# First two x products interleaved with the shift and scale blocks, three u products and w_v moved in an eight-core hybrid layer

## What was changed

It sums the x products of other heads 0 and 1 chunk by chunk, in six psum banks, between the last w_ada blocks of shift1 and scale1, together with the scaling of hT; for that only eight of these sixteen blocks are taken in the norm stage (thirteen before). The other heads take eight of the remaining w_ada blocks in place of sixteen, and the last eight move to the v products. Three u products move into the last three own heads, in place of the x products that these don't have. w_v is stored in four pieces of two units in place of two pieces of four, and the ring may place a piece in any free units. To make room, TA and TI have three buffers, not four, and vt and the u results lie elsewhere.

```diff
-    w_v = din("w_v", [2, 128, 8192])
+    w_v = din("w_v", [4, 128, 4096])
...
-    nbank = [8]
+    nbank = [6]
...
+    apgi = [0]
+
+    def abank():
+        apgi[0] ^= 1
+        return psum[:, (6 + apgi[0]) * 512:(6 + apgi[0]) * 512 + 4]
...
-    for i in range(2):
-        src[("v", i)] = (w_v[i], 4, (16, 512))
+    for i in range(4):
+        src[("v", i)] = (w_v[i], 2, (8, 512))
...
-                return
+                free = [q for q in range(0, NUNIT - n + 1) if ring_free(q, n)]
+                if not free:
+                    return
+                p = free[0]
...
-        p = bank() if v < 2 else psum[:, 3584 + 4 * (v * 8 + k):3584 + 4 * (v * 8 + k) + 4]
+        p = abank() if v < 2 else psum[:, 3584 + 4 * (v * 8 + k):3584 + 4 * (v * 8 + k) + 4]
...
         norm_group(i)
-        for _ in range(1 + i % 2 if i < 6 else 1):
+        if i >= 2:
             next_mod()
     scale_oth()
-    while vk:
+    wx = [acquire("x", h) for h in range(2)]
+    xp = [bank() for _ in range(6)]
+    xdone = 0
+    while True:
+        for c in range(xdone, done[1]):
+            for h in range(2):
+                for t, (a, n_) in enumerate(((0, 512), (512, 512), (1024, 2))):
+                    T.mm([(xp[h * 3 + t][:, 0:n_], wx[h][0][:, c, :], hTo[:, c, a:a + n_], c == 0, c == 15)])
+            scale_own(c)
+        xdone = done[1]
+        if not vk:
+            break
+        next_mod()
         next_mod()
         scale_oth()
-    for c in range(16):
-        scale_own(c)
+    for h in range(2):
+        release(wx[h][1])
     nbank[0] = 7
-    pgi[0] %= 7
+    pgi[0] = 6
...
+    def oth_ev(h, ps_):
+        x = oxr[h % 2]
         for t in range(2):
-            p = bank()
-            T.mm([(p, w[:, c, :], hTo[:, c, t * 512:(t + 1) * 512], c == 0, c == 15) for c in range(16)])
-            act(oxr[:, t * 512:(t + 1) * 512], p, AF.Identity)
-        p = bank()
-        T.mm([(p[:, 0:2], w[:, c, :], hTo[:, c, 1024:1026], c == 0, c == 15) for c in range(16)])
-        release(n)
-        act(oxr[:, 1024:1025], p[:, 0:1], AF.Identity, scale=pkc("MASK", 0))
-        act(oxr[:, 1025:1026], p[:, 1:2], AF.Identity, scale=pkc("MASK", 1))
+            act(x[:, t * 512:(t + 1) * 512], ps_[t], AF.Identity)
+        for t in range(2):
+            act(x[:, 1024 + t:1025 + t], ps_[2][:, t:t + 1], AF.Identity, scale=pkc("MASK", t))
...
+    cho = at(CH, [128, 8, NOWN], BF16, "cho")
+    gu = [at(o_, [128, NOWN], F32, "gu") for o_ in (X16, X16 + 6144, R5 + 12288)]
+    o = X16 + 12288
     uxr = at(o, [128, W], F32, "uxr")
     uxc = [at(o + (1 + i) * WB, [128, W], F32, "uxc") for i in range(2)]
     o += 3 * WB
     uxb = at(SGU, [128, NOWN], BF16, "uxb")
     gow = [at(SGU + 3072 + i * 1024, [128, 4, 128], BF16, "gow") for i in range(2)]
-    TA, TI, MH = [], [], []
-    for d in range(4):
-        MH.append(at(o, [128, W], F32, "MH"))
-        TA.append(at(o + WB, [128, W], F32, "TA"))
-        TI.append(at(o + 2 * WB, [128, W], F32, "TI"))
-        o += 3 * WB
+    gb = {}
+    for nm in ("TA2", "TA1", "TI1", "MH1", "MH0", "TI2", "TA0", "TI0", "MH2", "MH3"):
+        gb[nm] = at(o, [128, W], F32, nm[0:2])
+        o += WB
+    TA = [gb[f"TA{i}"] for i in range(3)]
+    TI = [gb[f"TI{i}"] for i in range(3)]
+    MH = [gb[f"MH{i}"] for i in range(4)]
...
+    def own_u(h):
+        w, n = acquire("u", h)
+        for t in range(3):
+            p = bank()
+            T.mm([(p, w[:, c, :], hT[:, c, t * 512:(t + 1) * 512], c == 0, c == 15) for c in range(16)])
+            act(gu[h % 3][:, t * 512:(t + 1) * 512], p, AF.Gelu_apprx_tanh)
+        release(n)
...
-        return (h % 2) * 2 + d
+        u = 2 * h + d
+        return TA[u % 3], TI[u % 3], MH[u % 4]
...
-    for h in range(3):
-        oth_x(h)
-        if h < 2:
-            oth_conv(h)
-        if h == 0:
-            oth_te(0)
+    late = [(v, k) for v in (2, 3, 4) for k in range(8)]
+    oth_ev(0, xp[0:3])
+    oth_conv(0)
+    oth_ev(1, xp[3:6])
+    oth_te(0)
+    oth_conv(1)
+    oth_x(2)
     oth_pre(0)
...
-        for k in range(2 * h, 2 * h + 2):
-            mod_block(2 + k // 8, k % 8)
+        for _ in range((1, 2, 1, 1, 1, 1, 1, 0)[h]):
+            mod_block(*late.pop(0))
...
-        blocks = [(4 + k // 8, k % 8) for k in range(2 * h, 2 * h + 2)]
+        blocks = [late.pop(0) for _ in range(2)]
...
         if h + 3 < 8:
             own_x(h + 3)
+        else:
+            own_u(h - 5)
         own_out(h)
-    mod_late()
-    nbank[0] = 8
     T.dma("sp", st_d, st_t[:, :], "st", final=True)
 
     wsT = at(SGU, [128, 8, 128], BF16, "wsT")
     sgb = at(SGU + 2048, [128, 8, 128], F32, "sgb")
     T.dma("sp", sgb[:, :, :], bass.AP(sgub_d.tensor, 0, [[0, 128], [128, 8], [1, 128]]), "sgb")
     T.dma("pool", wsT[:, :, :].rearrange("p a b -> p (a b)"), sgu_wT, "wsT")
-    cho = at(CH, [128, 8, NOWN], BF16, "cho")
-    VT = X16
+    VT = R5
     vt = at(VT, [128, 12, 512], BF16, "vt")
-    gt = [at(VT + 12288 + i * 2048, [128, 512], F32, "gt") for i in range(2)]
-    gti = [0]
     for vb in range(2):
-        w, n = acquire("v", vb)
+        wv = [acquire("v", kb * 2 + vb) for kb in range(2)]
         for ci in range(12):
             p = bank()
-            T.mm([(p, hT[:, c, ci * 128:(ci + 1) * 128], w[:, c, :], c == 0, c == 15) for c in range(16)])
+            T.mm([(p, hT[:, c, ci * 128:(ci + 1) * 128], wv[c // 8][0][:, c % 8, :], c == 0, c == 15) for c in range(16)])
             act(vt[:, ci, :], p, AF.Gelu_apprx_tanh)
-        release(n)
+            if ci % 3 == 2:
+                mod_block(5, vb * 4 + ci // 3)
+        for _, n in wv:
+            release(n)
         for hh in range(4):
             h = vb * 4 + hh
-            w, n = acquire("u", h)
+            if h > 2:
+                own_u(h)
             for t in range(3):
-                p = bank()
-                T.mm([(p, w[:, c, :], hT[:, c, t * 512:(t + 1) * 512], c == 0, c == 15) for c in range(16)])
-                g = gt[gti[0] % 2]
-                gti[0] += 1
-                act(g[:, :], p, AF.Gelu_apprx_tanh)
                 pm = bank()
                 T.mm([(pm[:, k * 128:(k + 1) * 128], vt[:, t * 4 + k, hh * 128:(hh + 1) * 128], wsT[:, h, :], True, True) for k in range(4)])
                 p4 = pm.rearrange("p (k q) -> p k q", k=4)
                 tt(p4, p4, mid(sgb[:, h, :], 4), ALU.add)
-                tt(cho[:, h, t * 512:(t + 1) * 512], pm, g[:, :], ALU.mult)
-            release(n)
+                tt(cho[:, h, t * 512:(t + 1) * 512], pm, gu[h % 3][:, t * 512:(t + 1) * 512], ALU.mult)
+    mod_late()
+    nbank[0] = 8
...
-    ORD = [2, 3, 4, 5, 6, 7, 0, 1]
+    ORD = [3, 4, 5, 6, 7, 0, 1, 2]
```

More of the change, by code:

```diff
@@ L524, in emit @@
     ts(hbi[:, :], pkc("GIB", 0, 24), 0.5, None, ALU.mult)
-    oxr = at(r5 + 4096, [128, 1028], F32, "oxr")
+    oxr = [at(r5 + 4096, [128, 1028], F32, "oxr"), at(X16, [128, 1028], F32, "oxr")]
     oxc = [at(r5 + 8224 + i * 4096, [128, 1024], F32, "oxc") for i in range(2)]
@@ L536, in conv @@
             stt(dst, xr[:, lo + k:lo + k + n], pkc(wname, h * 4 + k), dst, ALU.mult, ALU.add)
-    memset(oxr[:, 1024:1028], 0.0)
+    for b in oxr:
+        memset(b[:, 1024:1028], 0.0)
     def oth_x(h):
         w, n = acquire("x", h)
-        for t in range(2):
-            p = bank()
-            T.mm([(p, w[:, c, :], hTo[:, c, t * 512:(t + 1) * 512], c == 0, c == 15) for c in range(16)])
-            act(oxr[:, t * 512:(t + 1) * 512], p, AF.Identity)
-        p = bank()
-        T.mm([(p[:, 0:2], w[:, c, :], hTo[:, c, 1024:1026], c == 0, c == 15) for c in range(16)])
-        release(n)
-        act(oxr[:, 1024:1025], p[:, 0:1], AF.Identity, scale=pkc("MASK", 0))
-        act(oxr[:, 1025:1026], p[:, 1:2], AF.Identity, scale=pkc("MASK", 1))
+        ps_ = [bank() for _ in range(3)]
+        for t, (a, n_) in enumerate(((0, 512), (512, 512), (1024, 2))):
+            T.mm([(ps_[t][:, 0:n_], w[:, c, :], hTo[:, c, a:a + n_], c == 0, c == 15) for c in range(16)])
+        release(n)
+        oth_ev(h, ps_)
+    def oth_ev(h, ps_):
+        x = oxr[h % 2]
+        for t in range(2):
+            act(x[:, t * 512:(t + 1) * 512], ps_[t], AF.Identity)
+        for t in range(2):
+            act(x[:, 1024 + t:1025 + t], ps_[2][:, t:t + 1], AF.Identity, scale=pkc("MASK", t))
     def oth_conv(h):
-        ts(both[:, 2 * h:2 * h + 2], rev(oxr[:, 1:3]), 1.0, None, ALU.mult)
-        conv(oxc[h % 2][:, :], oxr, 0, 1024, "CONVWO", h)
+        x = oxr[h % 2]
+        ts(both[:, 2 * h:2 * h + 2], rev(x[:, 1:3]), 1.0, None, ALU.mult)
+        conv(oxc[h % 2][:, :], x, 0, 1024, "CONVWO", h)
         ts(oxb[:, :], oxc[h % 2][:, :], 1.0, None, ALU.mult)
@@ L585, in emit @@
     WB = 6208
-    o = X16
+    cho = at(CH, [128, 8, NOWN], BF16, "cho")
+    gu = [at(o_, [128, NOWN], F32, "gu") for o_ in (X16, X16 + 6144, R5 + 12288)]
+    o = X16 + 12288
     uxr = at(o, [128, W], F32, "uxr")
@@ L645, in st_ @@
     def st_(h, d):
-        return (h % 2) * 2 + d
```

(29 more changed lines are left out.)

## The computation

```python
def _layer(x, cond, h0, n_chunks, p):
    shift1, scale1, gate1, shift2, scale2, gate2 = _modulation(cond, p['w_ada'], p['b_ada'])
    h = _rmsnorm(x, p['norm1_g']) * (1.0 + scale1) + shift1
    proj = h @ p['w_in']                     # columns: y | x | u | v, 1024 each
    y_rg, x_rg = proj[..., :D_RG], proj[..., D_RG:2 * D_RG]
    uv = jax.nn.gelu(proj[..., 2 * D_RG:])
    xc = _centred_dwconv(x_rg, p['conv_w'], p['conv_b'])
    hf, hf_last = _rglru_dir(xc, h0[:, 0], ..., reverse=False)   # gates, then a linear scan
    hb, hb_last = _rglru_dir(xc, h0[:, 1], ..., reverse=True)
    rg_out = jax.nn.gelu(y_rg) * (hf + hb)
    ch_out = _chunk_sgu(uv[..., :D_CH], uv[..., D_CH:], p['sgu_w'], p['sgu_b'], n_chunks)
    mix = jnp.concatenate([rg_out, ch_out], axis=-1) @ p['w_out']
    x = x + gate1 * mix
    h2 = _rmsnorm(x, p['norm2_g']) * (1.0 + scale2) + shift2
    return x + gate2 * (jnp.square(jax.nn.relu(h2 @ p['w_ff1'])) @ p['w_ff2'])
```

## Baseline

| | before |
|---|---|
| time, median of 3 (range) | 2290.52 us (2290.33 to 2290.89) |
| the profiled execution, its own time | 2289.07 us |
| its span, slowest core | 2287.5 us (all cores 2262.2 to 2287.5) |
| TensorE, VectorE, ScalarE busy | 2104.6, 833.2, 576.2 us |
| 0 to 172 us (load stage) | TensorE 102.79 us busy, granted clock 0.84, DMA share 0.99, 228 GB/s |
| 172 to 345 us (other heads) | TensorE 128.70, VectorE 104.96, ScalarE 121.75; clock 0.72, DMA share 0.80 |
| 345 to 555 us (own heads) | TensorE 192.90, VectorE 189.49, ScalarE 170.21; clock 0.93, DMA share 0.69 |
| 555 to 745 us (v, u, mixing) | TensorE 173.28; clock 0.96, DMA share 0.46 |
| 745 to 2287.5 us (projection, feed-forward) | TensorE 1506.91; clock 0.99 |
| software queue (the weights) | 224.15 MB, 56.5% of 16 engines' span |
| hardware queue (x, results) | 59.48 MB, 7.6% of 16 engines' span |

### Profiler output for the unedited kernel

One profiled execution on the slowest core, in us unless ns is written; L12 is line 12 of the kernel. 1 busy time (PEld: TensorE's weight loads), 2 busy tenths in 40 slices (PEclk: granted clock), 3 DMA queues, 4 the chain that ended last, 5 costly groups with the idle time before them and its releaser, 6 DMA issues.

```text
span 2287.5 us, 33099 instructions; the slowest of 8 cores (2262.2 to 2287.5 us)
## 1 busy us (share of the span) xinstructions
PE 2104.6 (92%) x13264; PEld 1225.8 (54%) x13264; DVE 833.2 (36%) x1142; ACT 576.2 (25%) x851; POOL 129.2 (6%) x241
## 2 busy tenths in 40 slices
PE   6565879995999999999999999999999999999995
PEld 5452434442444555566656665655565656666663
DVE  2353857999122456532111222223421111222224
ACT  2237766887111121111000111101111000111100
POOL 0000110001000000000000000000000000000000
PEclk9787767998999999999999999999999999999997
DMA  9994997667722867555555555555985555555552
GB/s 237 222 224 81 156 157 123 116 107 124 196 38 56 206 121 176 107 95 109 95 108 95 109 95 109 95 109 112 227 177 96 108 97 107 97 107 96 107 93 111
DMA packets 50117, 285.73 MB, mean 125 GB/s; under 512 B 5808, under 2 KB 6960, under 8 KB 23856
## 3 DMA queue, kind: packets, MB, share of 16 engines
q0 software_dynamic: 34128, 224.15, 56.5%
q1 hardware_dynamic: 15840, 59.48, 7.6%
HBM read 488.85 MB, written 18.89 MB: 222 GB/s over the span
## 4 chain that ended last, share of the span: by engine, by line
PE 80%; DMA 7%; DVE 6%; ACT 4%; issue 3%; DVEq 0%; ACTq 0%; SPq 0%; POOLq 0%
PE ps L154 80%; DMA w_ada<-w_ada 2%; DMA w_x<-w_x 1%; DMA xso<-x_oth 1%; DVE xA L317 1%; ACT hT L303 1%; DMA xso<-x_own 1%; DVE oxc L317 1%; DVE xB L317 1%; ACT sq L303 1%; DMA w_v<-w_v 1%; DVE h2T L313 1%; ACT MH L303 1%; ACT L303 1%; DVE rs L327 0%
## 5 line engine op out<-in xcount | busy, mean ns | idle before, releaser
L154 PE MATMUL ps<-h2T,w_ff 128*128 128x512 bf16 (+1 forms) x4096 | 667.7, 326 | 1.4 <-DVE ps L308 1.4
L154 PE MATMUL ps<-aT,w_ff 128*128 128x512 bf16 (+1 forms) x4096 | 666.3, 326 | 0.0
L154 PEld LDWEIGHTS ps<-h2T,w_ff 128*128 128x128 bf16 x4096 | 401.1, 98 | 267.9 <-issue 3.6
L154 PEld LDWEIGHTS ps<-aT,w_ff 128*128 128x128 bf16 x4096 | 400.8, 98 | 264.8
L303 ACT ACTIVATE aT<-ps 128x512 bf16<-128x512 f32 (+1 forms) x256 | 125.0, 491 | 875.7 <-DVE ps L308 875.5
L308 DVE TENSOR_SCALAR ps<-ps 128x512 f32<-128x512 f32 (+1 forms) x256 | 144.0, 565 | 474.5 <-PE ps L154 474.5
L317 DVE SCALAR_TENSOR_TENSOR xA<-ps,modT,xA 128x512 f32<-128x512 f32 (+1 forms) x160 | 98.7, 617 | 533.7 <-PE ps L154 533.7
L173 POOL DMA_DIRECT2D w_ff<-w_ff x128 | 67.8, 530 | 1275.5 <-PE ps L154 1252.0
L303 ACT ACTIVATE sq<-xA 128x512 f32<-128x512 f32 x90 | 47.1, 523 | 343.6 <-DVE xA L317 343.6
L154 PE MATMUL ps<-sqo,ones 128*128 128x256 f32 (+1 forms) x352 | 90.0, 418 | 34.1 <-ACT sqo L303 34.0
L154 PE MATMUL ps<-hT,w_x 128*128 128x512 bf16 x384 | 95.9, 414 | 10.4 <-ACT TA L303 7.4
(11 more groups left out here) (107 smaller groups left out, 1346.0 us busy)
## 6 DMA issues: line engine op xcount, KB each, us to landing
w_ff<-w_ff POOLq DMA_DIRECT2D x128, 1024.0 KB, 8.0
w_ada<-w_ada POOLq DMA_DIRECT2D x48, 1024.0 KB, 17.2
w_out<-w_out POOLq DMA_DIRECT2D x16, 1024.0 KB, 9.5
xso<-x_own SPq DMA_DIRECT2D x6, 2048.0 KB, 18.4
y_own<-xA SPq DMA_DIRECT2D x32, 384.0 KB, 5.1
xso<-x_oth SPq DMA_DIRECT2D x4, 2048.0 KB, 24.6
w_x<-w_x POOLq DMA_DIRECT2D x16, 512.0 KB, 16.0
xA<-x_res SPq DMA_DIRECT2D x16, 384.0 KB, 18.2
```

The costliest lines, as they stand in the source:

```text
L154: ins = E.matmul(m[0], lhsT=m[1], rhs=m[2], start=m[3], stop=m[4])
```

## Expected

Transfers, not TensorE, were taken to fill the load stage, and VectorE the own heads. Gains of 29 + 5 + 11 = 45 us, less a few for spoiled overlaps, gave 2249 us, range 2230 to 2269.

## Measured

Change in run time: -0.92%.

| | before | changed |
|---|---|---|
| time, median | 2290.25 us (20 runs, lowest 2286.09) | 2269.01 us (20 runs, lowest 2261.72) |
| ratio | | 0.9908, 95% interval 0.9883 to 0.9933 |
| measured again with the experiments | 2281.51 us | 2268.10 us, ratio 0.9941 (0.9923 to 0.9959) |
| cores 4 to 7, span in the profile | 2262.2 to 2287.5 us | 2254.8 to 2263.9 us |

The kernel is faster by 0.6 to 0.9%, a third to a half of what was forecast.

A forecast was written before the change was run, and what follows sets the result against it.

The forecast's parts named there:

- The load stage: Up to the second gate round: both x products and the hT scalings lie under the loads, so it comes 29 us sooner.
- That charge: In the load stage: two added w_x tiles lengthen the loads by about 5 us, subtracted within the 29 us.
- this risk: Load stage: held-back w_ada blocks starve the transfers, the last eight land nearly 50 us later, time about 2300 us; slower 0.04.
- The other heads: Second gate round to first own y: eight blocks fewer free waits for transfers, 5 us of about 9 counted as gain.
- The last own heads: Three u products fill idle TensorE there: heads grow by about 27 us, the 16.72 us wait for w_v goes.
- The v and u stage: After the own heads: 31 us of u products leave, eight w_ada blocks cost 6.5 us, a w_v wait about 3.
- a wait for the second w_v pair: In the v products: the second pair, now behind one u product instead of four, costs a wait of about 3 us.
- 31 + 16.7 - 27: Last own heads and u stage: u products moved out, plus w_v wait gone, less growth of the heads, given as 20.5 us.

## Review

### Why the prediction was half right

The forecast was 2249 us, 41 us off; the change took 13 to 21 us off, and 2269 is at the very edge of the range. The direction and most of the places were right, the sum was not. The main cause of the measured gain is that work was taken out of full stretches, eight w_ada blocks out of the other heads, where the transfers were 0.94 busy, and three u products out of the full u stage into idle time of TensorE. Either of the two moves is enough for it: with the blocks alone put back the kernel took 2265.8 us, with the u products alone put back 2266.4 us, with both put back 2282.6 us, as long as before (2281.5). The main cause of the missing part is the load stage, where w_ada transfers were issued late; with two blocks multiplied ahead of the first chunk products the kernel took 2259.3 us instead of 2268.1.

- **The load stage: 29 us forecast, 2 to 4 us measured.** The second gate round began at 219.0 us in the median, before at 221.0, and with this stage alone put back at 223.0. The forecast let the two x products and the scalings lie under the loads and charged 5 us, for two more w_x tiles. That charge is the step that failed: the last block was multiplied 23.5 us later (171.0 to 194.5 us in the medians). What the step was to gain came for the most part, 25.5 of the 34.5 us: from the last block to the first gate round it took 14.2 us instead of 32.0, and from there to the second 10.3 instead of 18.0. The charge took the transfers as saturated whatever the order. They go on only as ring units come free, and a unit comes free when TensorE has multiplied its block. In the changed order the x products of eight chunks stood ahead of two landed blocks, from 143 to 153 us on one core, and the transfers of that core were idle for 11.6 of the 20 us from 140 to 160. With two blocks multiplied first the gap was gone (share 0.97) and the last block came at 183.5 us, 11.0 of the 23.5 us sooner. The other 12.5 us, the two tiles among them, are not divided by any run.
- **The forecast named this risk and priced it wrongly**: eight blocks in series, 50 us, time about 2300. Measured were 23.5 us: from 160 us on the transfers were full again (share 1.02 on one core), so that one gap was lost and not a wait per block.
- **A second bound stands close behind.** The 29 us of hT scalings on ScalarE started, in every version, only when the norm had ended. With thirteen blocks taken early again, the transfers had no gap, but the norm stage ended at 162.5 us instead of 139.1, the scalings ran from 167.8 to 196.6 us on one core, and the time was 2266.0 us, the same within about 2 us. Only the version that ended the norm early and kept the transfers busy gained, 8.8 us.
- **The other heads: 5 us forecast, 14 us measured** (133.3 to 119.5 us from the second gate round to the first own y). The 9 us of waits for transfers that the forecast counted were there, 8.6 us in the median core, and went to nothing. The step that failed here is that it counted waits alone. TensorE was busy for 114.1 us of this stretch before and for 94.6 after. About 8 of these 19.5 us are the eight blocks, at 1 us each, which the forecast didn't book as a gain here; the rest goes with the granted clock, 0.73 in this stretch before and 0.86 after. Against it stand waits for VectorE and ScalarE, which grew from 10.8 to 24.7 us, more than the 4 us that the forecast left for them.
- **The last own heads: nearly right.** They and the w_v wait were to cost 10 us net; it was 11.6 us (208.7 to 220.3). That the own heads are bound by VectorE, 55.3 of 57 us busy, and give nothing, held.
- **The v and u stage: 21.5 us forecast, 14.2 us measured** (172.9 to 158.7). Eight blocks there were priced at their 6.5 us of TensorE; they cost 14.1 us, as the run without them shows: TensorE was busy for 150.5 us with them and 141.3 without, and idle for 8.2 us and 3.3. The idle time is waits (3.67 us for one block, 3.17 for w_u, 1.5 and less for VectorE on one core). The busy time is the blocks and the clock after the waits: a product of 48 matmuls that takes 10.3 us took 12.7 and 13.0 us right behind such a wait. At a granted clock of 1.00 its matmuls of 512 columns started 216 ns apart; behind the wait of 3.67 us the clock was 0.50, the level of 1.2 GHz, ten starts lay 427 ns apart, and then it rose to 1.00 within the product. The Trainium skill, "TensorE: Matmul & The Clock Gate", section "Wait — 56ns, not 53.3ns?", has 215.7 ns for the warm array and 426.7 ns for the cold one; the trace agrees with both. The 3 us that the forecast put on a wait for the second w_v pair did not come, and its 31 + 16.7 - 27 is 20.7, not 20.5, which changes nothing.
- **The parts don't add.** Each of the two moves undone alone costs nothing; undone together they cost 14.4 us. The u products cover the waits that the blocks bring into the v stage: with the u products there the blocks cost 6.2 us (180.1 to 186.3), without them 14.1 us (144.6 to 158.7). What remains open is why the version with both put back isn't faster than the kernel before, since it keeps the new load stage and w_v in four pieces. Its profile shows what stands against the 14.6 us wait for w_v that it saves (median core): 7.0 us of waits for the second w_v pair, a late weight tile of the own gates on five cores, and 24.5 us of waits for transfers in the other heads, where the kernel before had 8.6. Its transfers lay idle from 140 to 160 us (share 0.32 to 0.47 on its eight cores, 1.01 to 1.02 before) and were 0.91 busy in the other heads, which leaves little room to make that up. That this is the reason is argued, not shown: no run closed the gap with the blocks back, and none put w_v back into two pieces, the free choice of ring units, or the fourth TA and TI buffer.

### What to carry to other kernels

When weights stream through a ring of buffers whose units are freed by the engine that uses them, put the small operations that free a unit ahead of the long ones that don't need it, and look at the transfers' share in the stretch where the order changes: a gap there comes back as a late last block (here 11 us of it for a gap of about 12). When work is taken out of a stretch, count its own time and the clock as well as the waits that it causes. Before moving work into the idle time of an engine, ask in both stretches what else that work was covering; undo two moved parts one at a time and together, since each may hide the other's cost. And take a lead from the median of the cores, not from the slowest one, whose lateness may belong to that execution.

### What the runs showed of the hardware

The cost of the transfers that cast from float32 to bfloat16 fits their source bytes. In the profile of before, the software queue, which casts, moved 224.15 MB of bfloat16 in 56.5% of 2287.5 us, 173 GB/s, and the hardware queue 59.48 MB without a cast in 7.6%, 342 GB/s; twice 173 is 346. So by this estimate a w_ada block of 1 MB costs about as much transfer time as a 2 MB tile of x, about 6 us, and the transfers were full (share 1.02) at only 166 to 170 GB/s in the profile's count from 160 to 200 us of the changed kernel. The two queues differ in more than the cast, and no run moved the same bytes with and without one, so the cast as the cause is argued and not shown.

A short wait can cost more than its length. After a wait of 3.67 us in a stretch where TensorE was otherwise full, the granted clock was 0.50 at the start of the next product of 48 matmuls, which took 12.7 us instead of 10.3; after a wait of 0.77 us the product took 10.3.
